# A seven-product block at the start of each MLP chunk's down phase, and up evictions moved one step later, in a float32 decoder trunk

## What was changed

The first down trip of each chunk gets a fourth quad, at slab 0 (with rows 1 of both column halves first in the order), so it has quads at 0, 6, 10 and 14. Its weight sums are formed in steps 4 to 7 of the last up trip (`quad_at`). All evictions of up groups move one step later and into two parts, done in the two steps after the group (`hidden_due`): part 0 sums, scales and squares, part 1 makes the low half and the operand forms. For the last up group these two steps lie in the down trip. The last up trip is unrolled on ScalarE and VectorE.

```diff
--- before.py
+++ after.py
@@ -109,6 +109,7 @@
 
 
 PAIR = [(0, 0), (0, 1), (1, 0), (1, 1), (0, 2), (1, 2), (0, 3), (1, 3), (0, 4), (1, 4), (0, 5), (1, 5)]
+EARLY = [(0, 1), (1, 1), (0, 0), (1, 0)]
 PAIR_ENDS = {False: [(0, 6), (1, 6), (0, 7), (1, 7)], True: [(0, 6), (0, 7), (1, 6), (1, 7)]}
 P_BANK = {"P1": 0, "P6": 1, "P7": 2, "P5": 3}
 T1, T3, T2, T4 = range(4)
@@ -140,6 +141,8 @@
         return [(n, i, KDOWN) for n, i in PAIR + PAIR_ENDS[False]] + ph.slabs[16:]
     if not (ph.name == "down" or ph.name == "mix" and t == 0):
         return ph.slabs
+    if ph.name == "down" and t == 0:
+        return [(n, i, KDOWN) for n, i in EARLY + PAIR[4:] + PAIR_ENDS[False]]
     return [(n, i, KDOWN) for n, i in PAIR + PAIR_ENDS[last_trip(ph, c, t)]]
 
 
@@ -149,7 +152,16 @@
         return (6, 10, 14)
     if ph.name != "down":
         return ()
+    if t == 0:
+        return (0, 6, 10, 14)
     return (6,) if last_trip(ph, c, t) else (6, 10, 14)
+
+
+def quad_at(ph, c, t, k):
+
+    if k >= ph.nslabs and ph.name == "up" and isinstance(t, int) and t == ph.trips - 1:
+        ph, t, k = PH["down"], 0, k - ph.nslabs
+    return (ph, c, t, k) if k in quads(ph, c, t) else None
 
 
 def quad_of(ph, c, t, k):
@@ -157,7 +169,7 @@
     at = quads(ph, c, t).index(k)
     if ph.name == "A":
         return t * 3 + at
-    return GATE_QUADS + at if ph.name == "mix" else c * (3 * PH["down"].trips) + t * 3 + (at + GATE_QUADS + MIX_QUADS)
+    return GATE_QUADS + at if ph.name == "mix" else c * 7 + t * 4 + (at + GATE_QUADS + MIX_QUADS)
 
 
 def pair_of(ph, c, t):
@@ -176,7 +188,7 @@
 
     if ph.name in ("mix", "down") and t:
         return ph, c, t - 1
-    if ph.name == "up" and isinstance(t, int) and not (isinstance(c, int) and c == 0):
+    if ph.name == "up" and isinstance(t, int) and t == 0 and not (isinstance(c, int) and c == 0):
         return PH["down"], c - 1, PH["down"].trips - 1
     return None
 
@@ -199,6 +211,19 @@
 MIX_SQ = (5, 6, 7, 15)
 
 
+def hidden_due(ph, c, t, k):
+
+    if ph.name == "up" and k >= KFULL:
+        return (t, 0, k - KFULL) if k < KFULL + 2 else None
+    if k >= 2:
+        return None
+    if ph.name == "up" and not (isinstance(t, int) and t == 0):
+        return t - 1, 1, k
+    if ph.name == "down" and isinstance(t, int) and t == 0:
+        return PH["up"].trips - 1, 1, k
+    return None
+
+
 def step_of(table, ph, t, k):
 
     return table.get((ph.name, t, k)) if isinstance(t, int) else None
@@ -209,10 +234,10 @@
 WARM_GAP = 3
 
 
-def walk(eng, body):
-
-    def loop(name, c=0, first=0):
-        with eng.Fori(first, PH[name].trips) as t:
+def walk(eng, body, split=False):
+
+    def loop(name, c=0, first=0, last=0):
+        with eng.Fori(first, PH[name].trips - last) as t:
             body(PH[name], c, t)
 
     body(PH["glu"], 0, 0)
@@ -233,7 +258,9 @@
         body(PH["mix"], 0, t)
     def chunk(c):
         body(PH["up"], c, 0)
-        loop("up", c, first=1)
+        loop("up", c, first=1, last=1 if split else 0)
+        if split:
+            body(PH["up"], c, PH["up"].trips - 1)
         for t in range(PH["down"].trips):
             body(PH["down"], c, t)
 
@@ -601,17 +628,17 @@
                 if not (isinstance(s, int) and s == 0):
                     act.wait_ge(slab_used, s)
                 q = ahead % RING
-                if ahead - 1 in quads(ph, c, t):
+                if quad_at(ph, c, t, ahead - 1):
                     act.activation(half_rows(w_hi[:, q], 1), half_rows(w_raw[:, raw], 1), ACT.Copy).then_inc(hi_done, 1)
                 else:
                     act.activation(w_hi[:, q], w_raw[:, raw], ACT.Copy).then_inc(hi_done, 1)
 
             def forms_hi(ph, c, t, k):
 
-                if k + 2 in quads(ph, c, t):
-                    act.wait_ge(t_raw, quad_of(ph, c, t, k + 2) * 2 + 2)
+                if quad_at(ph, c, t, k + 2):
+                    act.wait_ge(t_raw, quad_of(*quad_at(ph, c, t, k + 2)) * 2 + 2)
                     act.activation(forms_of(ph)[:, 0, 2:4, :], w_sums[:, 2:4, :], ACT.Copy).then_inc(t_hi, 1)
-                if k + 1 in quads(ph, c, t):
+                if quad_at(ph, c, t, k + 1):
                     act.activation(forms_of(ph)[:, 0, 0:2, :], w_sums[:, 0:2, :], ACT.Copy).then_inc(t_hi, 1)
 
             def first_product(ph, c, t, k):
@@ -755,6 +782,17 @@
                 act.activation((h_forms, mix_forms)[made // 3][:, made % 3, 0, :, :].rearrange("p f n -> p (f n)"),
                                pair[2][:, :, :].rearrange("p e n -> p (e n)"), ACT.Copy).then_inc(f_hi, 1)
 
+            def hidden_hi(c, t, n, part):
+
+                j = t * 2 + n
+                if part == 0:
+                    act.wait_ge(hid_f, c * 8 + j + 1)
+                    act.activation(m_hl[:, bass.ds(j * 2, 2), 0, :], pair[n][:, :, :], ACT.Copy).then_inc(hid_hi, 1)
+                elif n:
+                    act.wait_ge(f_raw, c * 8 + t * 2 + (2 * AHEAD_FORMS + 2))
+                    act.activation(a_forms[:, bass.ds(t, 1), 0, :, :].rearrange("p o f n -> p (o f n)"),
+                                   pair[2][:, :, :].rearrange("p e n -> p (e n)"), ACT.Copy).then_inc(f_hi, 1)
+
             def mix_hi(j):
 
                 for m in range(4):
@@ -771,6 +809,8 @@
                     if ph.name == "A" and k == 15:
                         gate_copies(t)
                     hi(ph, c, t, k)
+                    if hidden_due(ph, c, t, k):
+                        hidden_hi(c, *hidden_due(ph, c, t, k))
                     forms_hi(ph, c, t, k)
                     if quads(ph, c, t) and k == quads(ph, c, t)[-1] + 1:
                         first_product(ph, c, t, k)
@@ -852,14 +892,6 @@
                             mix_hi(NBLK - 1)
                             act.wait_ge(var2, 1)
                             act.activation(mix_stat[:, 2, :], mix_stat[:, 1, :], ACT.Sqrt).then_inc(root2, 1)
-                        if ends:
-                            j = t * 2 + n
-                            act.wait_ge(hid_f, c * 8 + j + 1)
-                            act.activation(m_hl[:, bass.ds(j * 2, 2), 0, :], pair[n][:, :, :], ACT.Copy).then_inc(hid_hi, 1)
-                            if n:
-                                act.wait_ge(f_raw, c * 8 + t * 2 + (2 * AHEAD_FORMS + 2))
-                                act.activation(a_forms[:, bass.ds(t, 1), 0, :, :].rearrange("p o f n -> p (o f n)"),
-                                               pair[2][:, :, :].rearrange("p e n -> p (e n)"), ACT.Copy).then_inc(f_hi, 1)
                     if last_trip(ph, c, t):
                         if k in (3, 4):
                             act.wait_ge(p_sum, P_SUMS * pair_of(ph, c, t))
@@ -868,7 +900,7 @@
                         if k == 12:
                             closing_squares()
 
-            walk(act, trip)
+            walk(act, trip, split=True)
             act.wait_ge(rstd3, 2)
             act.wait_ge(y_gain, 2 * NBLK)
             act.activation(yg_tok[:, 1, W2:], yg_tok[:, 1, W2:], ACT.Copy, scale=tok_stat[:, 2, 1:2]).then_inc(scaled[3], 1)
@@ -883,7 +915,7 @@
                 q, raw = (k + LOOKAHEAD) % RING, raw_slot(ph, t, k + LOOKAHEAD)
 
                 dve.wait_ge(hi_done, s + (LOOKAHEAD + 1))
-                if k + LOOKAHEAD - 1 in quads(ph, c, t):
+                if quad_at(ph, c, t, k + LOOKAHEAD - 1):
                     dve.tensor_tensor(half_rows(w_lo[:, q], 1), half_rows(w_raw[:, raw], 1),
                                       half_rows(w_hi[:, q], 1).bitcast(F32), ALU.subtract).then_inc(lo_done, 1)
                 else:
@@ -1232,6 +1264,31 @@
                     dve.scalar_tensor_tensor(h_hl[:, tile, 1, :], mix_t(tile), par[:, PR_G2 + tile:PR_G2 + tile + 1],
                                              h_hl[:, tile, 0, :].bitcast(F32), ALU.mult, ALU.subtract).then_inc(r_lo, 1)
 
+            def hidden(c, t, n, part):
+
+                up = PH["up"]
+                j, g, p = t * 2 + n, group_of(up, c, t, n), pair[n][:, :, :]
+                if part == 0:
+                    dve.wait_ge(slab_used, slab_of(up, c, t, KFULL * (n + 1)))
+                    dve.wait_ge(half_copied, copies(up, c, t, n))
+                    dve.tensor_tensor(p, acc[:, bank(up, n):bank(up, n) + 2, 0:SEQ], second[:, :, :],
+                                      ALU.add).then_inc(half_sum, 1)
+                    dve.wait_ge(half_sum, g + 1)
+                    dve.tensor_tensor(p, p, both(rstd), ALU.mult).then_inc(evac_done, 1)
+                    dve.wait_ge(evac_done, g + 1)
+                    dve.scalar_tensor_tensor(p, p, 0.0, p, ALU.max, ALU.mult).then_inc(hid_f, 1)
+                else:
+                    if n:
+                        dve.wait_ge(hid_f, c * 8 + j + 1)
+                        a_sums(c * 4 + t + AHEAD_FORMS)
+                    dve.wait_ge(hid_hi, c * 8 + j + 1)
+                    dve.tensor_tensor(m_hl[:, bass.ds(j * 2, 2), 1, :], p,
```

(64 more changed lines are left out.)

## The computation

```python
D_MODEL, SEQ, D_FF = 2048, 256, 4 * 2048            # DEPTH = 1, BATCH = 1, float32
def reference(x, ...):
    ...                                              # three token mixers, gates, output projection
    x = x + merged @ w_mix_out[l]
    h = rmsnorm(x, norm_ffn_g[l])
    x = x + jnp.square(jax.nn.relu(h @ w_up[l])) @ w_down[l]
    return rmsnorm(x, final_g)
```

## The kernel as it stood

| | |
|---|---|
| time, median of 3 | 1507.89 us (1505.58, 1507.89, and one of 6056.24) |
| profiled execution: time, span | 1507.7 us, 1505.9 us |
| PE busy, share of the span | 1494.2 us, 99% |
| DVE busy | 1246.8 us, 83% |
| ACT busy | 780.3 us, 52% |
| granted TensorE clock, mean | 0.998 |
| `w_hi` of a slab, ACT L607 | 1057 ns |
| `w_lo` of a slab, DVE L890; of half a slab, L887 | 1222 ns; 15.1 us for 22 |
| up eviction on DVE: L1438, L1440, L1487, L1493, each | about 0.69 us |

### One profiled run, no edit

One profiled execution on the slowest core, in us unless ns is written; L12 is line 12 of the kernel. 1 busy time (PEld: TensorE's weight loads), 2 busy tenths in 40 slices (PEclk: granted clock), 3 DMA queues, 4 the chain that ended last, 5 costly groups with the idle time before them and its releaser, 6 DMA issues.

```text
span 1505.9 us, 21223 instructions
## 1 busy us (share of the span) xinstructions
PE 1494.2 (99%) x7606; PEld 1264.0 (84%) x7606; DVE 1246.8 (83%) x1670; ACT 780.3 (52%) x979; POOL 2.0 (0%) x11
## 2 busy tenths in 40 slices
PE   9999999999999999999999999999999999999998
PEld 7888888888888888888888888888888888888886
DVE  5668889988889879998976779987898779987897
ACT  6544444455554456556565455545554545544554
POOL 0000000000000000000000000000000000000000
PEclk9999999999999999999999999999999999999999
DMA  9655665655556566665555656655656556556652
GB/s 297 196 182 189 190 196 179 211 180 176 177 176 202 190 201 196 209 204 188 198 183 180 193 183 210 209 187 176 209 196 208 169 196 212 194 180 206 211 205 89
DMA packets 210028, 291.12 MB, mean 193 GB/s; under 512 B 9275, under 2 KB 129155, under 8 KB 209826
## 3 DMA queue, kind: packets, MB, share of 16 engines
q1 hardware_dynamic: 209954, 290.14, 58.8%
HBM read 287.48 MB, written 2.10 MB: 192 GB/s over the span
## 4 chain that ended last, share of the span: by engine, by line
PE 99%; DVE 0%; ACT 0%; DMA 0%; issue 0%; SPq 0%; DVEq 0%
PE acc L1539 27%; PE acc L1559 14%; PE acc L1560 14%; PE acc L1561 14%; PE acc L1537 13%; PE acc L1609 3%; PE acc L1608 3%; PE acc L1610 3%; PE acc L1532 2%; PE acc L1636 1%; PE acc L1534 1%; PE acc L1702 0%; PE acc L1723 0%; PE acc L1580 0%; PE acc L1579 0%; PE acc L1578 0%
## 5 line engine op out<-in xcount | busy, mean ns | idle before, releaser
L607 ACT ACTIVATE w_hi<-w_raw 128x1024 fp32r<-128x1024 f32 x502 | 524.5, 1057 | 437.9 <-PE acc L1561 237.5
L890 DVE TENSOR_TENSOR w_lo<-w_raw,w_hi 128x1024 fp32r<-128x1024 f32 x502 | 605.9, 1222 | 139.5 <-ACT w_hi L607 135.8
L1539 PE MATMUL acc<-h_hl,w_hi 128*128 128x512 f32 x1740 | 547.1, 396 | 0.0
L1537 PEld LDWEIGHTS acc<-h_hl,w_lo 128*128 128x128 f32 x1740 | 322.7, 188 | 73.1 <-DVE w_lo L1044 1.0
L1537 PE MATMUL acc<-h_hl,w_lo 128*128 128x256 f32 x1740 | 343.9, 279 | 0.6 <-DVE w_lo L1044 0.6
L1539 PEld LDWEIGHTS acc<-h_hl,w_hi 128*128 128x128 f32 x1740 | 265.5, 189 | 0.0
L1559 PE MATMUL acc<-w_hi,m_hl 128*128 128x512 f32 x424 | 165.3, 390 | 0.0
L1560 PE MATMUL acc<-w_lo,m_hl 128*128 128x512 f32 x424 | 165.0, 389 | 0.0
L1561 PE MATMUL acc<-w_hi,m_hl 128*128 128x512 f32 x424 | 165.0, 389 | 0.0
L1559 PE MATMUL acc<-w_hi,h_hl 128*128 128x512 f32 x336 | 132.3, 394 | 0.0
L1561 PE MATMUL acc<-w_hi,h_hl 128*128 128x512 f32 x336 | 130.9, 390 | 0.0
(11 more groups left out here) (268 smaller groups left out, 1654.9 us busy)
## 6 DMA issues: line engine op xcount, KB each, us to landing
w_raw<-in_w_in SPq DMA_DIRECT2D x197, 512.0 KB, 4.1
w_raw<-in_w_up SPq DMA_DIRECT2D x128, 512.0 KB, 4.3
w_raw<-in_w_down SPq DMA_DIRECT2D x128, 512.0 KB, 4.6
w_raw<-in_w_mix_out SPq DMA_DIRECT2D x32, 512.0 KB, 3.9
w_raw<-in_w_sconv_out SPq DMA_DIRECT2D x16, 512.0 KB, 3.6
w_raw<-in_w_attn_out SPq DMA_DIRECT2D x16, 512.0 KB, 3.6
w_raw<-in_w_conf_out SPq DMA_DIRECT2D x16, 512.0 KB, 3.8
bias_row<-in_gate_b SPq DMA_DIRECT2D x10, 256.0 KB, 3.9
```

Of the source, the lines that this page charges most:

```text
L607: act.activation(w_hi[:, q], w_raw[:, raw], ACT.Copy).then_inc(hi_done, 1)
L890: dve.tensor_tensor(w_lo[:, q], w_raw[:, raw], w_hi[:, q].bitcast(F32), ALU.subtract).then_inc(lo_done, 1)
L1537: pe.matmul(*narrow[m], start=False, stop=False)
L1539: last = pe.matmul(*wide[m], start=False, stop=final)
```

## A guess before measuring

The prediction took TensorE to bound the kernel where the change acts. From 1507.5 us it took 2.7 for saved matmuls and added 17 of waiting, giving 1522 us, 8 times in 10 between 1507 and 1529.

## Measured

Run time went up by 0.75%.

The time went from 1507.49 us (median; 1505.58 to 1507.89 without one execution of 6056.24) to 1518.95 us (1514.63 to 1520.21, six runs). The ratio is 1.0075, with a 95% interval of 1.0064 to 1.0087: slower by 11.5 us. The profiled execution took 1520.21 us, and its span is 1518.4 us against 1505.9.

A forecast was written before the change was run, and what follows sets the result against it.

The forecast's parts named there:

- the saving: Down phase: three matmuls of 512 columns fewer per chunk, 0.68 us each time, 2.7 us over four chunks.
- the lookahead hides all that comes after the first block: Down phase, after the first block's wait: the three-slab lookahead hides the rest, so no further wait is counted.
- the mechanism of the wait: Last up trip: VectorE starts late, loses time behind ScalarE and has added work; TensorE waits for the weight sums' last split.
- the wait of a chunk: Before the first down matmul: TensorE waits about 4.3 us per chunk, 17 us in all.
- some dispatch: Last up trip, VectorE: an unsized addition to 2 + 21.2 + 2, giving about 26 to 27 us.
- a late start of 2 us: Last up trip: VectorE in phase only about 2 us after its start, as ScalarE first copies a half and one slab.
- 21.2 of work: Last up trip: VectorE's 16.71 us plus 4.5 net added make 21.2 us of work in 22.33 us.
- 2 of idle time: Last up trip, step 1: VectorE loses nearly 2 us as the slab's rounding stands behind the hidden tile's copy.
- the durations shown for the new operations: Last up trip, VectorE: one large difference 1.22, two small 0.69 each, two splits 1.22 each; 5.04 us, 4.5 net.
- The rival, that VectorE's lead suffices: Start of the down phase: lookahead lead readies the sums, no new wait, only saved matmuls count, 1505 us.

## Looking back

### Why the kernel became slower, and what the prediction had right and wrong

**The cause.** The new block of seven products at the start of each chunk's down phase needs four weight sums. VectorE finishes their last split about 2.1 us after TensorE's last up matmul is over (in chunk 2 at 1249.49 us, for 1247.34), and TensorE starts again 0.24 us later. It stands still for 2.3 to 2.4 us in each of the four chunks, 9.4 us in the profiled execution, where before it never waited in the MLP. Behind three of these four standstills its clock ran at half level for some 3.4 us. What shows it: with the early block alone, and the evictions as they were, the kernel took 1518.58 us; with the evictions alone it took 1505.74, against 1506.97 for the kernel before; and with the whole change, but TensorE's products put in such an order that those needing the late sums come last, it took 1505.81 us. In that kernel VectorE still ends 2.3 us into the down phase (in chunk 1 at 1070.80, for a start at 1068.49), but four products (12 matmuls at 0.227 us, 2.7 us) cover it. So the wait is for the sums and for nothing else that comes at the same time.

**The sum of the profiled execution**, span 1518.4 for 1505.9 us, +12.5. All of it lies in the MLP, whose first matmul starts at 806.49 us after the change and at 806.47 before. A block of 21 matmuls at full clock takes 4.76 us, where 24 took 5.44: -2.7 for four. Idle 9.4, and 0.6 more because the idle time counts from a matmul's end, 0.39 us after its start, while matmuls otherwise follow each other at 0.23: +10.0. The four blocks lasted 6.50, 4.88, 6.51 and 6.39 us from their first matmul to the next slab's. The one at full clock shows that the restart costs 0.12 (0.5 for four), and the other three are slower than it by 1.62, 1.63 and 1.51: +4.8. Together 12.6 us. With the standstills filled by useless matmuls the same count gives 9.8 for the delay and 0.5 for the restart, less 2.7: 7.6 us, for 7.5 measured.

**Right: the saving.** The prediction took 0.68 us for three matmuls, 2.7 us in all. The kernel with TensorE's products reordered shows 1.2 us of it in the medians (1505.81 for 1506.97), which is not clear of nothing (ratio 0.9992, 0.9982 to 1.0002), and 1.4 us in its trace, counted from the first matmul of the MLP. The trace also shows where the rest goes: a new wait at the next block of seven, about 0.3 us in each chunk. The prediction also held that the lookahead hides all that comes after the first block. In the changed kernel it does: the four waits are TensorE's only ones in the MLP. Without them TensorE comes to its next block of seven (slab 6) earlier, and there the small wait appears.

**Right: the mechanism of the wait.** The prediction held that VectorE starts the last up trip late, stands idle behind ScalarE once more, and with its added work ends the sums after TensorE's last up matmul. In chunk 2 VectorE began 1.9 us after the trip's first matmul (1226.74 for 1224.85; 2 were forecast). It then stood idle for 1.65 us behind ScalarE's rounding, which came after the copy of the hidden tile, as the prediction had it, and for 0.26 us later (nearly 2 forecast). It was then busy without a break to the end of the sums. Average load would not have told this: over the span VectorE is busy 83% before and after. The idle time is no price of the moved evictions, though: with them put back to the end of their group the four waits were 10.1 us for 9.4, since VectorE then stood idle elsewhere in the trip (in chunk 2 six times, 3.8 us together, for 3.7 in three).

**Wrong in size: the wait of a chunk.** It was given as 4.3 us, 17 in all; measured are 2.3 to 2.4, and 10.0 us in all with the counting above. Most of the excess is the "some dispatch" of the prediction. Its parts, a late start of 2 us, 21.2 of work and 2 of idle time, make 25.2 us, and a wait of 4.3 behind a trip of 22.3 puts the end at 26.6: 1.4 us of dispatch that no row gave. In chunk 2 the sums ended 24.64 us after the trip's first matmul: 1.89 of late start, 1.91 of idle time and 20.84 of work. The work was 0.4 us under the forecast, mostly because the prediction added up the durations shown for the new operations, 1.22 us for 128x1024 and 0.69 for 128x512. The starts lie closer where an operation doesn't need the result just made: 1.13 to 1.14 us apart (1246.00, 1247.14, 1248.27) or 0.60 (1244.80 to 1245.40), so the durations overlap by 0.08 to 0.09 us. For these operations dispatch had the wrong sign.

**Missed: the clock.** The prediction had no term for it. The granted clock was 0.53, 0.53 and 0.55 in 3.6 us behind three of the four waits, for the most part the lower level of 1.2 GHz, and 1.00 behind the fourth, whose wait of 2.39 us was as long as another's. Ten useless matmuls ahead of each wait kept it at 1.00 behind all four, and gave 1515.16 us for 1518.95. Whether a given wait lowers the clock is not settled by its length here, and the scatter goes with it: executions of the changed kernel lie between 1514.63 us (mean clock 0.998) and 1520.21 us (0.995), those of the filled one within 0.3 us. Over all kernels, the mean clock was under 0.998 in 7 of 10 executions with standstills and in none of 43 without. The Trainium skill, on the page "TensorE: Matmul & The Clock Gate", in the section "Wait — 56ns, not 53.3ns?", gives 426.7 ns from start to start for 512 columns at the lower clock and 215.7 at the upper one. The trace agrees at the lower clock (seven intervals of 0.427 us from 900.09 to 903.08), and shows 0.227 at the upper, 11 ns more, in the down phase, where each matmul loads its own weights.

The two errors are of opposite sign: 17 forecast for 10.0 of waiting, and nothing for 5.3 of lower clock and restart. The predicted 1522 us is therefore nearer to the measured 1518.95 than its terms are, and that nearness is luck.

**The rival, that VectorE's lead suffices** and only the saving remains (1505 us), did not hold: the lead of three slabs covers the splits of slabs that come later, but the last split of the sums is made in the very step before the block that uses them.

### What to carry to other kernels

Before moving work from the bounding engine to another that is idle 17% of the time, lay out the other engine's steps in time up to the point of use; the free time may lie before the waits and not where the work must be done. When a late operand can't be made earlier, order the consumer so that what doesn't need it goes first: here this alone turned 11.5 us of loss into none. Look at the order on the other engine as well: between the two splits of the sums VectorE forms the `w_lo` of a slab that is used only after the block (at 1247.14, 1.13 us to the next start). Taking the last split first might shorten the wait by that much, an estimate that no run here tests. Count a short standstill of TensorE with what it may cost in clock afterwards, and price the two apart by filling the standstill with useless matmuls.

### What the runs showed of the hardware

- After a pause of 2.3 to 2.4 us in an otherwise busy TensorE its clock was at 1.2 GHz in three of four places of one execution, for some 3.4 us, with 1.5 to 1.6 us lost each time, beside the pause itself. With the pauses filled by useless matmuls it stayed at 2.4 GHz in all four places. In the one profiled execution of the block alone, pauses of 2.5 to 2.6 us were followed by it in one place of four (clock 0.67 from 1420.8 to 1426.0 us).
- VectorE operations of 128x1024 that don't need each other's results start 1.13 to 1.14 us apart, though each is shown with 1.22 us.
